# A looped expert program on TensorE, and a third kind of token block of up to 32 tokens, in an fp32 diffusion step with a mixture of experts

## Chip, core and metric

The kernel runs on one core of one Trainium2 chip. The metric is device microseconds from the start to the end of one launch, as the median of several runs. Everything is fp32.

## What is computed

Two layers (DEPTH = 2) work on 384 tokens of 1,024 features: 128 context tokens and 256 latent ones. Each layer has a normalisation, one input projection, three parallel mixers (neighbourhood attention, a short gated convolution, differential attention), an output projection, and a mixture of 16 experts. Cut to the part that the change touches:

```python
def _moe(h, w_router, b_router, w1, w3, w2):
    scores = sigmoid(h @ w_router)
    # best of 4 groups, then the top 2 experts in it; gates = their scores, normalised
    ...
    a = jnp.einsum('bld,edf->blef', h, w1)      # d = 1024, f = 256, e = 16
    g = jnp.einsum('bld,edf->blef', h, w3)
    hid = jax.nn.silu(a) * g * gates[..., None]
    return jnp.einsum('blef,efd->bld', hid, w2)
```

So each token goes through two experts, 768 token rows per layer in all. Which experts get them is known only when the router has run. An expert's weights are 2,048 KB (w1 and w3, called "up" below) and 1,024 KB (w2, "down").

## The kernel before, in words

**Blocks.** VectorE (DVE) counts each expert's tokens, sorts the experts by that number, largest first, and cuts each one's tokens into blocks of 128. The last block of an expert is a *half* block if it has at most 64 tokens, else a full one. For the inputs here layer 0 has 13 active experts with 5 full and 10 half blocks, layer 1 has 9 active experts with 5 full and 8 half ones (10 full and 18 half in all). Of the 18 half blocks 15 have at most 32 tokens: 8 in layer 0, 7 in layer 1. The tables that DVE writes (`tabu`: each expert's first block, number of full blocks, kind of its last block; `is_half`: the kind of each block) are read by the other engines into registers, which steer branches.

**Weights.** SyncE (SP) loads the experts in the sorted order into four weight buffers (`BUFS` = 4), the up part first (L397), then the down part (L402), and leaves out experts without tokens.

**One block.** GpSimd (POOL) gathers the block's token rows from memory (L1633). TensorE (PE) transposes them (`tokens_T`, L616), ScalarE (ACT) copies the transposed tokens out (`tokens_out`, L1005). PE multiplies them by the up weights: `up_full_block` (L629) has 8 matmuls of 128 rows by 512 columns, `up_half_block` (L638) has two strips of 64 rows, each with 256 of the 512 columns, 16 matmuls that work in pairs. ACT takes the exponential of the a half (L1014), DVE makes silu(a)·g of it (L1508 to L1515), PE transposes that (`hidden_T_full` L646, `hidden_T_half` L651), ACT copies it out (L1025), PE multiplies by the down weights (`down_full_block` L659, `down_half_block` L670), and ACT copies the result out (L1041) and issues its stores to memory (L1046): one for a full block, two for a half one.

**Order on PE.** All of it is written out: 16 `stage`s per layer, one for each expert in the sorted order, inside the loop over the layers. A stage, in the order of its instructions: wait for the up weights and branch on the number of full blocks (L697); the up product of its first block (L629 or L638); the transposes of the next block's tokens (L616); three register loads from the table for the *next* stage (`expert_table`, L679); the down product of the *previous* block (`last_down`, L684 to L688, with L659 or L670); the transpose of its own hidden block (L646 or L651); then, behind several branches, further blocks of the same expert (loop L718, and L724 for a half block at the end). A stage without tokens branches around everything but the loads and `last_down`.

**Names for the prediction.** PEq is PE's sequencer, which reads the program, the branches and the register loads. A branch's row stands under its line with the operation COMPARE_BRANCH, a register load under TENSOR_LOAD.

Of the kernel before, what the change touches and what calls it, by code (L numbers as in the profile page):

```python
# [27 lines left out]
P = 128  # L28
# [13 lines left out]
HALF = 64  # L42

# [20 lines left out]
T_FIRST, T_ACTIVE, T_COUNT, T_START, T_LAST, T_NONE, T_END, T_FULL, T_WHO = 0, 1, 2, 3, 19, 20, 21, 37, 53  # L64
# [15 lines left out]
(C_ID, C_SWAP, C_COS, C_SIN, C_MASK, C_LT4, C_NUM, C_TOK, C_PREV, C_ROWS, C_HALF, C_UTRI, C_IOTA) = (  # L80
    0, 128, 256, 512, 768, 832, 848, 880, 892, 1148, 1168, 1176, 1304)
N_KEPT = 1176
N_CONST = 1432
# [70 lines left out]
def hybrid_step_kernel(nc, walls, experts_in, x_in, cond_in, cache_in, bias_in, conv_in, lam_in, lamc_in, gain_in,  # L154
# [7 lines left out]
    with ExitStack() as ctx:  # L162
# [64 lines left out]
        is_half = sb("is_half", [P, COLS], U32)  # L227
# [116 lines left out]
        hid2, silu2 = (v.rearrange("p (j f) -> p j f", j=2) for v in (hid, silu))  # L344
        psA, psB, psC, psD = (psum[:, 0:2, :].rearrange("p a b -> p (a b)"), psum[:, 2, :],
                              psum[:, 4:6, :].rearrange("p a b -> p (a b)"), psum[:, 6, :])
        psD_a, psD_g = (psD.rearrange("p (j v f) -> p j v f", j=2, v=2)[:, :, v, :] for v in range(2))
# [3 lines left out]
        passed = {e: sem(f"passed_{e}") for e in ("sp", "pe", "act", "pool")}  # L351
# [86 lines left out]
        def _(pe):  # L438
# [194 lines left out]
            def up_half_block(L, i, w):  # L633
# [18 lines left out]

            def down_full_block(after, w):
# [10 lines left out]
            def down_half_block(after, w):  # L664
# [10 lines left out]
            def expert_buffer(r):  # L675
                return expert_w[:, r % BUFS * EXPERT:(r % BUFS + 1) * EXPERT]

            def expert_table(r):
                load = lambda at, low, high: pe.value_load(tabu[0:1, at + r:at + r + 1], min_val=low, max_val=high)  # L679
                return load(T_START, 1, BLOCKS * DEPTH + 1), load(T_FULL, 0, TILES), load(T_END, 0, 2)  # L680

            def last_down(L, r, end, after):

                with pe.If(end > 0):  # L684
                    pe.wait_ge(down_in[r % BUFS], (L * (E // BUFS) + r // BUFS + 1) * 16)
                    with pe.If(end > 1):
                        down_half_block(after, expert_buffer(r))
                    with pe.Else():  # L688
                        down_full_block(after, expert_buffer(r))
                    stop_here(pe, "pe")  # L690

            def stage(L, r, table, end_before):

                start, full_blocks, end = table
                w = expert_buffer(r)
                pe.wait_ge(up_in[r % BUFS], (L * (E // BUFS) + r // BUFS + 1) * 16)
                with pe.If(full_blocks > 0):  # L697
                    up_full_block(L, start, w)
                with pe.Else():
                    with pe.If(end > 0):  # L700
                        up_half_block(L, start, w)
                    stop_here(pe, "pe")
                with pe.If(end > 0):
                    tokens_T(L, start + 1)
                    stop_here(pe, "pe")
# [3 lines left out]
                with pe.If(end > 0):  # L709
                    with pe.If(full_blocks > 0):  # L710
                        hidden_T_full(start)
                    with pe.Else():
# [1066 lines left out]
```

## Time and profile before

| what | value |
|---|---|
| median of 3 runs | 1068.98 us (1068.83 to 1070.32) |
| the profiled execution | 1068.16 us |
| its span (first to last instruction) | 1066.3 us |
| mean granted TensorE clock | 0.886 |
| PE busy | 800.7 us (75%) |
| DVE busy | 345.6 us (32%) |
| ACT busy | 213.9 us (20%) |
| expert stages of layer 0 | 347.4 to 528.3 us |
| expert stages of layer 1 | 872.6 to 1021.4 us |

A granted clock of 1.00 is TensorE's upper level (2.4 GHz), 0.50 the lower one (1.2 GHz). In the rows below "issue" as the releaser of an idle stretch means that the engine waited for nothing that the profile shows; for PE this is time in which its sequencer had not yet handed out the next matmul. A matmul of one block appears as several records (a half block's up product as 32, its down product as 8, the eight token transposes as 8).

### The profile page before, as it was taken

What the parts mean: (1) busy time and instruction counts of PE and PEld (TensorE: products, weight loads), DVE (VectorE), ACT (ScalarE), POOL (GpSimd) and SP (SyncE); (2) the same over time, 40 slices, a digit from 0 to 9 for tenths busy, and PEclk for the clock granted to TensorE, in tenths of its full rate; (3) what the DMA queues carried; (4) which work ended last, traced back from release to release, by engine and by line L of the source; (5) the groups of instructions that cost most, each with busy time, mean ns of one, the idle gap of its engine ahead of it and who ended that gap; (6) DMA issues with size and microseconds to landing.
All of it is one profiled execution on the core that took longest, in us unless ns stands there. A gap on an engine that the chain in (4) does not pass through costs nothing.

```text
span 1066.3 us, 14079 instructions
## 1 busy us (share of the span) xinstructions
PE 800.7 (75%) x4044; PEld 514.3 (48%) x4044; DVE 345.6 (32%) x756; ACT 213.9 (20%) x513; POOL 123.0 (12%) x181
## 2 busy tenths in 40 slices
PE   4899998789980797867509999977899528987810
PEld 2675554457860353534208655544577514454500
DVE  1102103842757122111064021046527642221126
ACT  1310003542010122222124000044510001222210
POOL 0310100010120010012044000000001110011021
PEclk9999998999975799989758999989999559998965
DMA  9952493783254977897275422328420368569441
GB/s 379 367 219 87 161 415 136 282 354 118 88 209 177 356 242 271 339 386 285 63 286 220 157 80 79 118 70 322 193 79 11 129 241 340 192 220 349 164 142 63
DMA packets 39840, 223.63 MB, mean 210 GB/s; under 512 B 5008, under 2 KB 5840, under 8 KB 22832
## 3 DMA queue, kind: packets, MB, share of 16 engines
q1 hardware_dynamic: 19008, 155.50, 37.6%
q0 software_dynamic: 12240, 50.22, 13.3%
q10 hardware_dynamic: 8480, 16.33, 4.3%
q8 instruction: 81, 1.33, 0.5%
q14 instruction: 31, 0.25, 0.1%
HBM read 194.70 MB, written 27.33 MB: 208 GB/s over the span
## 4 chain that ended last, share of the span: by engine, by line
PE 60%; DVE 13%; issue 10%; DMA 5%; PEld 5%; ACT 3%; PEldq 2%; POOL 1%; ACTq 1%; POOLq 0%; DVEq 0%; SPq 0%
PE psum L499 18%; PE psum L629 7%; PE psum L638 7%; PE psum L496 6%; PE psum L584 4%; PE psum L670 3%; PE psum L659 3%; PEld psum L584 3%; DMA big<-in_weights 3%; PE psum L616 3%; PE psum L448 2%; PE psum L604 2%; DMA shared<-moe_rows,ridx 1%; DVE mxs L1211 1%; PE psum L462 1%
## 5 line engine op out<-in xcount | busy, mean ns | idle before, releaser
L499 PE MATMUL psum<-big 128*128 128x384 f32 x576 | 190.9, 488 | 2.7 <-issue 2.7
L499 PEld LDWEIGHTS psum<-big 128*128 128x128 f32 x576 | 108.6, 190 | 78.6 <-issue 8.3
L638 PE MATMUL psum<-big,shared 128*64 128x256 f32 x576 | 77.4, 428 | 33.3 <-issue 33.3
L1508 DVE TENSOR_SCALAR shared<-shared 128x128 f32<-128x128 f32 (+1 forms) x28 | 7.0, 251 | 258.1 <-ACT shared L1014 258.1
L584 PE MATMUL psum<-big 128*128 128x256 f32 x384 | 83.9, 380 | 2.0 <-ACT big L951 1.8
L629 PE MATMUL psum<-big,shared 128*128 128x512 f32 x160 | 79.6, 656 | 6.3 <-issue 4.0
L584 PEld LDWEIGHTS psum<-big 128*128 128x128 f32 x384 | 72.6, 190 | 12.9 <-issue 3.2
L638 PEld LDWEIGHTS psum<-big,shared 128*64 128x64 f32 x576 | 51.9, 155 | 54.7 <-issue 41.4
L496 PE MATMUL psum<-big 128*128 128x256 f32 x288 | 68.9, 400 | 7.6 <-DMA big<-in_weights 3.9
L448 PE MATMUL psum<-const,big 128*128 128x128 f32 x160 | 31.4, 308 | 51.4 <-ACT big L841 28.0
L496 PEld LDWEIGHTS psum<-big 128*128 128x128 f32 x288 | 57.1, 201 | 18.1 <-ACT big L848 7.5
L462 PE MATMUL psum<-big,condT 128*32 128x256 f32 x768 | 49.6, 393 | 20.6 <-DMA big<-in_weights 15.8
L448 PEld LDWEIGHTS psum<-const,big 128*128 128x128 f32 x160 | 19.6, 162 | 75.5 <-issue 63.9
L629 PEld LDWEIGHTS psum<-big,shared 128*128 128x128 f32 x160 | 32.8, 210 | 47.5 <-issue 44.5
L616 PE MATMUL psum<-const,shared 128*128 128x128 f32 x240 | 35.2, 292 | 19.4 <-DMA shared<-h_rows,gcol 19.4
L670 PE MATMUL psum<-big,shared 128*64 128x512 f32 x144 | 38.2, 652 | 15.3 <-issue 11.9
L1193 DVE TENSOR_TENSOR wide<-psum,const 128x256 f32<-128x256 f32 x16 | 6.8, 425 | 131.0 <-PE psum L511 131.0
L462 PEld LDWEIGHTS psum<-big,condT 128*32 128x32 f32 x768 | 30.7, 113 | 36.6 <-issue 25.1
L1005 ACT ACTIVATE shared<-psum 128x1024 f32<-128x1024 f32 x30 | 30.7, 1025 | 78.2 <-PE psum L616 77.7
L616 PEld LDWEIGHTS psum<-const,shared 128*128 128x128 f32 x240 | 31.0, 194 | 31.3 <-DMA shared<-h_rows,gcol 19.6
L1630 POOL COPY gcol<-gidx 128x1 uint32 x30 | 5.7, 189 | 293.3 <-PE psum L616 230.7
L920 ACT ACTIVATE big<-psum,mxs 128x384 f32<-128x384 f32 (+1 forms) x72 | 36.1, 507 | 11.6 <-issue 5.9
(217 smaller groups left out, 912.6 us busy)
## 6 DMA issues: line engine op xcount, KB each, us to landing
big<-in_weights SPq DMA_DIRECT2D x80, 1024.0 KB, 6.9
big<-in_experts SPq DMA_DIRECT2D x22, 2048.0 KB, 11.4
big<-in_experts SPq DMA_DIRECT2D x22, 1024.0 KB, 8.6
moe_rows<-ln_b POOLq DMA_DIRECT2D x3, 3584.0 KB, 25.4
moe_rows<-shared ACTq DMA_DIRECT2D x20, 256.0 KB, 5.9
moe_rows<-shared ACTq DMA_DIRECT2D x36, 128.0 KB, 6.8
ln_b<-in_ln POOLq DMA_DIRECT2D x4, 1024.0 KB, 6.3
gate_b<-mod_rows POOLq DMA_DIRECT2D x4, 1024.0 KB, 7.3
```

Source lines behind the costliest of these rows:

```text
L448: ins = pe.transpose(out[:, k * P:(k + 1) * P], src(k), ident)
L462: ins = pe.matmul(out[32 * g:32 * g + 32, :], condT[:, k, :], w[n][:, k, :], start=(k == 0), stop=(k == KC - 1), skip_group_check=True)
L496: ins = pe.matmul(bank(name)[:, 0:256], hT[:, k, part * P:(part + 1) * P], w[piece][:, k, :], start=(k == 0), stop=(k == KC - 1))
L499: ins = pe.matmul(bank(name)[:, 0:T], w[piece][:, k, part * P:(part + 1) * P], hT[:, k, :], start=(k == 0), stop=(k == KC - 1))
L584: ins = pe.matmul(y[:, 256 * n:256 * n + 256], mix[:, k, t * P:(t + 1) * P], w[:, k, :], start=(k == 0), stop=(k == KC - 1), skip_group_ch ...
L616: ins = pe.transpose(psA[:, k * P:(k + 1) * P], xg[b].rearrange("p (a k) -> p a k", k=KC)[:, :, k], ident)
L629: ins = pe.matmul(psD, xT[:, k * P:(k + 1) * P], w[:, 2 * DE * k:2 * DE * k + 2 * DE], start=(k == 0), stop=(k == KC - 1))
L638: ins = pe.matmul(psD[HALF * j:HALF * j + HALF, 0:DE], xT[:, k * P:k * P + HALF], w[:, 2 * DE * k + DE * j:2 * DE * k + DE * j + DE], star ...
L659: ins = pe.matmul(psC[:, 512 * n:512 * n + 512], hidT[:, k * P:(k + 1) * P], w[:, UP + D * k + 512 * n:UP + D * k + 512 * n + 512], start= ...
L670: ins = pe.matmul(psC[HALF * n:HALF * n + HALF, 0:512], hidT[:, HALF * k:HALF * k + HALF], w[:, UP + D * k + 512 * n:UP + D * k + 512 * n ...
L920: ins = act.activation(probs[:, i % 3, m, 0:nk], src, ACT.Exp, bias=mxs[:, i % 3, m:m + 1], accum_out=rsum[:, i % 3, m:m + 1])
L1005: act.activation(xT, psA, copy).then_inc(xT_ready, 1)
```

## The change

1. PE's expert program becomes a loop over four turns; a turn holds one stage for each weight buffer. The table is read with a register as index. Each stage reads its own four numbers at its start (a fifth read stands at the start of a turn), and all blocks of an expert go through one inner loop.
2. A third kind of block, *quarter*, holds up to 32 tokens: four strips of 32 rows, each with a quarter of the weight columns. The experts are counted, sorted and cut by quarters (32 tokens) in place of halves.
3. The columns of w1 and w3 are interleaved in quarters, so that full and half blocks are read through other views.
4. ACT and DVE branch over three kinds in place of two. A quarter block has four stores in place of two.

The expert program of PE has 430 instructions per stage before and 487 after; 16 stages per layer are written out before, 4 after.

```diff
+            def up_quarter_block(L, i, w):
+                pe.wait_ge(xT_ready, i + L + 1)
+                pe.wait_ge(hid_ready, i)
+                for k in range(KC):
+                    for j in range(4):
+                        ins = pe.matmul(psD[QUART * j:QUART * j + QUART, 0:P], xT[:, k * P:k * P + QUART],
+                                        w[:, 2 * DE * k + P * j:2 * DE * k + P * j + P],
+                                        start=(k == 0), stop=(k == KC - 1), skip_group_check=True)
+                ins.then_inc(up_full, 1)
...
+            def down_quarter_block(after, w):
+                pe.wait_ge(hidT_ready, after)
+                pe.wait_ge(yo_ready, after)
+                for k in range(2):
+                    for n in range(4):
+                        ins = pe.matmul(psC[QUART * n:QUART * n + QUART, 0:256], hidT[:, QUART * k:QUART * k + QUART],
+                                        w[:, UP + D * k + 256 * n:UP + D * k + 256 * n + 256],
+                                        start=(k == 0), stop=(k == 1), skip_group_check=True)
+                ins.then_inc(down_full, 1)
...
-            def stage(L, r, table, end_before):
-                start, full_blocks, end = table
-                w = expert_buffer(r)
-                pe.wait_ge(up_in[r % BUFS], (L * (E // BUFS) + r // BUFS + 1) * 16)
...
-                following = expert_table(r + 1) if r < E - 1 else None
-                if r:
-                    last_down(L, r - 1, end_before, start)
...
+            def stage(L, turn, q, end_before):
+                loads = L * (E // BUFS) + turn
+                start, end = table(turn, T_START + q, 1, BLOCKS * DEPTH + 1), table(turn, T_END + q, 0, 3)
+                blocks, full_blocks = table(turn, T_BLOCKS + q, 0, TILES), table(turn, T_FULL + q, 0, TILES)
+                w = expert_buffer(q)
...
+                pe.wait_ge(up_in[q], loads * 16 + 16)
+                with pe.If(end > 0):
+                    with pe.Fori(0, blocks) as j:
+                        i = start + j
+                        with pe.If(full_blocks - j > 0):
+                            up_full_block(L, i, w)
+                        with pe.Else():
+                            with pe.If(end > 2):
+                                up_quarter_block(L, i, w)
+                            with pe.Else():
+                                up_kind(L, i, w)
+                            stop_here(pe, "pe")
+                        tokens_T(L, i + 1)
+                        with pe.If(j > 0):
+                            pe.wait_ge(down_in[q], loads * 16 + 16)
+                            down_full_block(i, w)
+                        with pe.Else():
+                            down_before()
+                            stop_here(pe, "pe")
...
-                table, end = expert_table(0), None
-                for r in range(E):
-                    table, end = stage(L, r, table, end)
+                with pe.Fori(0, E // BUFS) as turn:
+                    end = table(turn, T_END - 1, 0, 3)
+                    for q in range(BUFS):
+                        end = stage(L, turn, q, end)
...
-                    with act.If(half_block > 0):
-                        stored(512, 2)
-                    with act.Else():
-                        stored(D, 1)
+                    by_kind(kind, lambda: stored(D, 1), lambda: stored(512, 2), lambda: stored(256, 4))
...
-                link(tt(grid(0, E, 6), cols(tokens, 6),
+                link(tt(grid(0, E, 12), cols(tokens, 12),
...
+                link(ts(grid(1, 1, E), quarts.rearrange("p (u e) -> p u e", u=1), 0.0, None, ALU.is_gt))
+                link(dve.tensor_reduce(tab[:, T_ACTIVE:T_ACTIVE + 1], pair[:, 1, 0:E], AX.X, ALU.add))
...
-    up = np.stack([w1.reshape(DEPTH, E, P, KC, 2, P), w3.reshape(DEPTH, E, P, KC, 2, P)], axis=5)
+    up = np.stack([w1.reshape(DEPTH, E, P, KC, 4, DE // 4), w3.reshape(DEPTH, E, P, KC, 4, DE // 4)], axis=5)
```

Before, on PE, the three loads of the next stage's numbers (L679) stand between the transposes of the next block's tokens (L616) and the down product of the previous block (L684 and on):

```order
L616 MATMUL psum<-const,shared 128x128 x7
L622 UNCONDITIONAL_BRANCH
L703 UNCONDITIONAL_BRANCH
L679 TENSOR_LOAD tabu
L679 ISA x2
L679 TENSOR_LOAD tabu
L679 ISA x2
L679 TENSOR_LOAD tabu
L679 ISA x2
L684 COMPARE_AND_BRANCH
L686 COMPARE_AND_BRANCH [waits down_in0]
L670 MATMUL psum<-big,shared 64x512 [waits yo_ready,hidT_ready]
```

They come behind matmuls that were handed out before them.

Now, on PE, the four loads (L709) stand at the start of a stage, behind the hidden transpose and the end of the inner loop of the stage before (L764 closes the part of the stage before that runs where that stage has no tokens), and ahead of the wait for the up weights (`up_in1`):

```order
L764 UNCONDITIONAL_BRANCH
L709 ISA
L709 TENSOR_LOAD tabu
L709 ISA x3
L709 TENSOR_LOAD tabu
L709 ISA x3
L709 TENSOR_LOAD tabu
L709 ISA x3
L709 TENSOR_LOAD tabu
L709 ISA x2
L736 COMPARE_AND_BRANCH [waits up_in1]
```

The loads have moved from behind the up product and the token transposes to a place ahead of the up product, with one more load and one more register instruction for each.

The up products on PE as they stand now, in the same stage: full (L630), quarter (L649) and half (L639), of which a block takes one:

```order
L739 COMPARE_AND_BRANCH
L627 ISA
L630 MATMUL psum<-big,shared 128x512 [waits hid_ready,xT_ready]
L630 MATMUL psum<-big,shared 128x512 x7
L739 UNCONDITIONAL_BRANCH
L742 COMPARE_AND_BRANCH
L645 ISA
L649 MATMUL psum<-big,shared 32x128 [waits hid_ready,xT_ready]
L649 MATMUL psum<-big,shared 32x128 x31
L742 UNCONDITIONAL_BRANCH
L635 ISA
L639 MATMUL psum<-big,shared 64x256 [waits hid_ready,xT_ready]
```

A block of up to 32 tokens goes from 16 matmuls of 64x256 to 32 of 32x128; its down product goes from 4 of 64x512 to 8 of 32x256 (L700).


## Rows read from the trace of the kernel before

**Rows 1.** The view by windows, expert stages of both layers; columns in its first line.
```profile
core 0: us, PE busy (x) PEld busy (x) DVE busy (x) ACT busy (x) POOL busy (x), PEclk, DMA share, GB/s
347.40:528.30 180.90, 143.07 (x668) 77.81 (x668) 32.00 (x60) 36.32 (x60) 20.88 (x37) 0.91 0.76 284
872.60:1021.40 148.80, 125.25 (x570) 67.06 (x570) 28.48 (x52) 31.96 (x52) 13.78 (x24) 0.91 0.65 239
```
**Rows 2.** Groups by line, PE, 428 to 528 us: busy, mean ns, idle before.
```profile
L638 PE MATMUL psum<-big,shared 128*64 128x256 f32 x288 | 40.6, 444 | 21.1 <-issue 21.1
L670 PE MATMUL psum<-big,shared 128*64 128x512 f32 x72 | 19.2, 654 | 8.6 <-issue 8.6
```
**Rows 3.** The same view, 938 to 1022 us.
```profile
L638 PE MATMUL psum<-big,shared 128*64 128x256 f32 x256 | 33.1, 417 | 11.7 <-issue 11.7
L670 PE MATMUL psum<-big,shared 128*64 128x512 f32 x64 | 17.1, 656 | 6.7 <-ACT shared L1025 3.4 <-issue 3.3
```
**Rows 4.** The chain from 996 to 1022 us: start, length, what; one half stage.
```profile
998.77 3.67 PE psum L638 x32
1002.44 1.09 PE psum L616 x8
1003.53 0.18 issue
1003.71 1.94 PE psum L670 x8
1005.65 0.26 PE psum L651
1005.91 0.86 issue
1006.77 3.67 PE psum L638 x32
```
**Rows 5.** The chain from 448 to 460 us, and (last row) from 470 to 493 us.
```profile
455.02 4.29 issue
...
487.15 4.52 issue
```
**Rows 6.** Line L697 on PE's sequencer, 428 to 528 us: ns min/median/max, first and last start.
```profile
L697 PEldq COMPARE_BRANCH  x10: 208/214/4070, 436.3 to 525.4; - x10
```
**Rows 7.** The page's queues: packets, MB; PE's instruction stream is q8.
```profile
q8 instruction: 81, 1.33, 0.5%
```
**Rows 8.** DMA from 873 to 1021 us: PE's instruction stream; from 347: loading of experts.
```profile
q8 instruction: 16, 0.26, 0.7%
...
big<-in_experts SPq DMA_DIRECT2D x11, 2048.0 KB, 12.2
```
**Rows 9.** Line L679 (the table loads of PE), 998 to 1006 us: ns, first and last start.
```profile
L679 PEldq TENSOR_LOAD <-tabu x3: 300/301/308, 1001.4 to 1002.7; - x3
L679 PEldq FUSED_REGOPS  x3: 146/146/151, 1001.7 to 1003.1; - x3
L679 PEldq SEQ_ASSERT  x3: 18/18/18, 1001.9 to 1003.3; - x3
```
**Rows 10.** The same line, 428 to 528 us.
```profile
L679 PEldq TENSOR_LOAD <-tabu x30: 296/306/982, 431.5 to 523.5; - x30
```
**Rows 11.** Groups of the page, whole span: busy, mean ns, idle before.
```profile
L638 PE MATMUL psum<-big,shared 128*64 128x256 f32 x576 | 77.4, 428 | 33.3 <-issue 33.3
L462 PE MATMUL psum<-big,condT 128*32 128x256 f32 x768 | 49.6, 393 | 20.6 <-DMA big<-in_weights 15.8
L670 PE MATMUL psum<-big,shared 128*64 128x512 f32 x144 | 38.2, 652 | 15.3 <-issue 11.9
```
**Rows 12.** ACT from 1008 to 1026 us: start, length, operation; the layer's last blocks.
```profile
1015.27 1.26 ACTq L1046 DMA_DIRECT2D moe_rows<-shared  x2
1017.22 0.28 ACT L1025 ACTIVATE shared<-psum 128x128 f32<-128x128 f32 x1 [2.21 <-issue]
1022.35 1.15 ACTq L1046 DMA_DIRECT2D moe_rows<-shared  x2
```
**Rows 13.** Windows of two neighbouring half stages; columns as in Rows 1.
```profile
480.01:491.67 11.66, 6.96 (x49) 4.33 (x50) 1.75 (x4) 2.45 (x5) 1.15 (x2) 1.00 1.00 413
491.67:501.08 9.41, 8.64 (x49) 5.37 (x50) 1.75 (x4) 1.90 (x3) 1.76 (x4) 0.82 0.32 130
```
**Rows 14.** Waits from 428 to 528 us: who waited for what; total, times, longest.
```profile
DVE shared L1508 <- ACT shared L1014: 80.2, 9, 12.1
...
ACT shared L1014 <- PE psum L638: 34.6, 8, 8.0
```

More of the change, by code:

```diff
@@ L651, in hidden_T_half, with hidden_T_quarter @@
                 pe.transpose(psB[:, 0:P], hid[:, 0:P], ident).then_inc(hidT_full, 1)
+            def hidden_T_quarter(i):
+                pe.wait_ge(hid_ready, i + 1)
+                strips = ident.rearrange("p (k w t) -> p w k t", k=2, w=2)
+                for n in range(2):
+                    ins = pe.matmul(psB[HALF * n:HALF * n + HALF, 0:HALF].rearrange("p (k t) -> p k t", k=2),
+                                    hid[:, 0:HALF], strips[:, n, :, :], start=True, stop=True, skip_group_check=True)
+                ins.then_inc(hidT_full, 1)
             def down_full_block(after, w):
@@ L684, in last_down, with expert_buffer, table @@
+            def expert_buffer(q):
+                return expert_w[:, q * EXPERT:(q + 1) * EXPERT]
+            def table(turn, at, low, high):
+                return pe.value_load(tabu[0:1, bass.ds(turn * BUFS + at, 1)], min_val=low, max_val=high)
+            def last_down(q, loads, end, after):
                 with pe.If(end > 0):
-                    pe.wait_ge(down_in[r % BUFS], (L * (E // BUFS) + r // BUFS + 1) * 16)
-                    with pe.If(end > 1):
-                        down_half_block(after, expert_buffer(r))
+                    pe.wait_ge(down_in[q], loads * 16)
+                    with pe.If(end > 2):
+                        down_quarter_block(after, expert_buffer(q))
@@ L731, in stage, with down_before @@
                     stop_here(pe, "pe")
-                return following, end
+            def stage(L, turn, q, end_before):
[3 more added lines that the diff above has]
+                w = expert_buffer(q)
+                def down_before():
+                    last_down((q - 1) % BUFS, loads + (q > 0), end_before, start)
+                pe.wait_ge(up_in[q], loads * 16 + 16)
[5 more added lines that the diff above has]
+                        with pe.Else():
+                            with pe.If(end > 2):
+                                up_quarter_block(L, i, w)
[6 more added lines that the diff above has]
+                            down_full_block(i, w)
+                        with pe.Else():
+                            down_before()
+                            stop_here(pe, "pe")
+                        with pe.If(full_blocks - j > 0):
+                            hidden_T_full(i)
+                        with pe.Else():
+                            with pe.If(end > 2):
+                                hidden_T_quarter(i)
+                            with pe.Else():
+                                hidden_T_half(i)
+                            stop_here(pe, "pe")
+                        stop_here(pe, "pe")
+                    stop_here(pe, "pe")
+                with pe.Else():
+                    down_before()
+                    stop_here(pe, "pe")
+                return end
@@ L1007, in block_kind, with by_kind, up_exps, exps_of @@
                 def block_kind(j):
[L1008 to L1011 removed]
+                    return act.value_load(kind_of[0:1, bass.ds(j, 1)], min_val=0, max_val=2)
+                def by_kind(kind, full, half, quarter):
+                    with act.If(kind > 1):
+                        quarter()
+                    with act.Else():
+                        with act.If(kind > 0):
+                            half()
+                        with act.Else():
+                            full()
+                        stop_here(act, "act")
+                def up_exps(i, kind):
+                    def exps_of(u):
                         act.wait_ge(up_full, i + 1)
                         act.wait_ge(hid_ready, i)
[L1014 to L1021 removed]
+                        act.activation(silu_u[:, 0:u, :], psD_a[:, 0:u, :], ACT.Exp, scale=-1.0).then_inc(up_exp, 1)
+                    by_kind(kind, lambda: exps_of(4), lambda: exps_of(2), lambda: exps_of(1))
+                def hidden_out(i, kind):
                     def copied(n):
```

149 lines of the change are left out of this document (55 added, 94 removed).

## Prediction

> **What bounds the kernel now.** I read first the view by windows, to see how large the changed part is. The two expert stretches last 180.9 and 148.8 us, and PE is busy in 143.1 and 125.3 of them [rows 1]. DVE and ACT are each busy under 37 us in either, so PE or what feeds it sets the pace. The reader should then ask what fills PE's 61 idle microseconds. The groups by line say it for the half blocks: ahead of the up and down products PE idles 29.7 us in nine stages of layer 0 [rows 2] and 18.4 us in eight of layer 1 [rows 3], nearly all put down to "issue", that is to PE's own sequencer. DVE and ACT wait for PE there and not the other way: DVE's first step waits for ACT's exponential, and that for PE's up product [rows 14]. Weights are not the limit either: they land in 12.2 us at the median [rows 8] and are asked for several stages ahead.
>
> The chain shows what an undisturbed half stage is made of [rows 4]: up 3.67, token transposes 1.09, a gap of 0.18, down 1.94, hidden transpose 0.26, a gap of 0.86, and the next up starts 8.00 us after the last. The gaps sum to 1.04. In other stages the gap ahead of the up product is 4.29 or 4.52 [rows 5], and in the same stretch one branch of L697 took 4.07 us where the median is 0.21 [rows 6]. I read those long branches as the sequencer waiting for its program: each of the 81 packets of the instruction queue carries 1.33 MB / 81 = 16.4 KB [rows 7], and a taken branch can jump past what has been brought. That is an inference; no row names the releaser. 17 half stages at 1.04 us of gap are 18 us, and 48 were idle, so some **30 us** are such stalls (29.7 + 18.4 - 17.7).
>
> **The change, part by part.**
>
> *Table loads.* The three loads of a stage take 1.9 to 2.0 us on the sequencer (first start 1001.4, last piece 1003.3 [rows 9]), 0.65 us each. In rows 4 they lie inside the 998.77 to 1003.53 in which PE is working on the up product and the token transposes, and so cost nothing. Now four of them stand between the hidden transpose and the up product. What was handed out before them is a hidden transpose of 0.26 us, and the next up product, its exponential and DVE's gate all queue behind them. With one more register instruction each (0.15 [rows 9]) that is 4 x 0.80 = 3.2, less 0.3 of cover: 2.9 us. There are 22 stages with tokens: 22 x 2.9 = **+64 us**. Bounds: if the loads overlapped but for the 0.30 of each, 4 x 0.30 - 0.3 = 0.9, +20 us; if each took the 0.98 of rows 10 in place of 0.30, 5.6, +124 us. I take the middle value, since the median in the busy stretch is also 0.31 [rows 10].
>
> *Quarter blocks.* 15 of the 18 half blocks become quarter ones. A half block's up product costs 77.4 / 18 = 4.30 us and its down product 38.2 / 18 = 2.12, averaged over clocks [rows 11]. The down product in four strips has half the columns: 1.06. The up product in four strips has 64 records of 128 columns. The nearest row is L462, the same four strips of 32 rows but with 256 columns: 49.6 / 768 = 65 ns each, 64 of them 4.1 us [rows 11]. If the columns set it, half of that, 2.1; if the number of records does, all 4.1. I take 2.2, because L638 with half as many records needs about the same 4.3 us for as many columns, so columns seem to set both. Gain per block 2.1 + 1.06 = 3.16, times 15 = **-47 us** (between -19 and -48).
>
> The Trainium skill, "TensorE: Matmul & The Clock Gate", section "Wait — 56ns, not 53.3ns?", says that with hardware decode off a matmul costs some 62 ns to issue however small it is. By it the up product would be 64 x 62 ns = 4.0 us and the gain of this part about -20 us. L462's 65 ns does not refute it, which is why that rival stands below.
>
> *Stores.* A quarter block has four store issues in place of two; two take 1.15 to 1.26 us on ACT [rows 12]. Inside a layer ACT's idle time hides them. At a layer's end they do not: the hidden copy ahead of the last down product stands behind one set, and the last block's stores are a second. 2 x 1.15 x 2 layers = **+4.6 us**.
>
> *Tables on DVE.* The compare over twice as many columns and about two more small steps per layer, ahead of the first gather that PE waits for: some 0.25 us each, **+1 us**. ACT's and DVE's third branch costs tenths, hidden in DVE's wait of 80 us [rows 14]. The number of blocks, gathers and bytes of weights stays.
>
> *The loop itself.* Whether it removes the 30 us of stalls is the open question. In the kernel before each stretch of program is run once per layer, so no row shows what happens when PE jumps back a long way. I put it at nothing: a jump back that must fetch the program again costs a stall like those of rows 5 (4.3 - 0.9 = 3.4 us, three per layer, +20 us at worst), and inside a turn the stages still jump over the blocks they don't need. If the loop's program stays in place, all 30 us go.
>
> The Trainium skill, "Runtime: NRT & Kernel Launch", section "Instruction fetch mechanics", says that PE holds 2,048 instructions, filled in order in blocks of 256, and that a taken branch outside what is held forces a fetch. By its size the loop of 4 x 487 instructions would just fit, by its order of filling it may not. The page's rule on branches speaks against the loop. The instruction queue's 16 packets in the second expert stretch [rows 8] will tell.
>
> **Sum.** -47 + 64 + 4.6 + 1 + 0 = +22.6. The profiled execution took 1068.2 us, 0.8 below the median of the runs, so the forecast is 1068.2 + 22 = **1090 us**: a quarter stage is 8.00 - 3.0 + 2.9 + the stalls as they are, and the six stages of long experts and the three half ones have the loads without a gain. With the terms' spread (stalls 10 us either way, loads 8) it lies between 1074 and 1104.
>
> **Rivals.**
>
> *A: the loop's program stays in place* (faster). Then gaps of 4.29 and 4.52 us [rows 5] fall to the branches and the loads. 30 us of stalls go: 1090 - 30 = 1060, and 1048 to 1070 with the loads' spread. It decides from the point where 24 of the 30 us are gone; below that the loads win. For it: the stalls sit on single branches [rows 6], and a loop brings only a quarter of the instructions. Against: no row shows a page of program used twice. Chance 0.27, of which 0.23 is faster and 0.04 within the bound.
>
> *B: a colder TensorE.* Of two neighbouring half stages, the one after the long gap of 4.52 had a granted clock of 0.82 and PE busy 8.64 us, the other 1.00 and 6.96 [rows 13]. If gaps of 4 to 5 us stand in every stage, the lower level (1.2 GHz) could hold in most quarter stages: +1.7 x 15 = +26, 1116 us. Against: some gaps of over 3 us were followed by full clock. Chance 0.14.
>
> *C: the quarter's up product is no shorter than the half's*, since the records set it. Then 4.1 in place of 2.2, 15 x 1.9 = +29: 1119 us. Chance 0.08.
>
> *D: the parts cancel*, for instance half of the stalls gone and the loads overlapped: 1068. Chance 0.05.
>
> **How the numbers follow.** The forecast has 0.46, A 0.27, B 0.14, C 0.08, D 0.05. A measurement of this kernel can tell about 0.2% (2 us) from no change. Faster takes A's 0.23 and 0.02 of D; within the bound lie A's 0.04 and D's 0.03; slower is the rest, 0.68. The range leaves out the lower part of A and the upper part of B and C, about a tenth each: 1056 to 1116. The likeliest case alone has 1074 to 1104.
>
> **What would show it.** Right: in the chain a gap of 4 us or more ahead of each up product, the four loads (L709) inside it, and an up product of about 2 us. The instruction queue tells the loop: as many packets as before or more in an expert stretch if it is fetched again, clearly fewer if it stays. A is right if no branch of PE takes over 1 us after the first turn. B is right if the granted clock in the quarter stages falls below 0.8. C is right if L649's 64 records take over 3.5 us at full clock. The prediction fails if the stages' period falls below 9 us, or if the loads turn out to lie beside other work.

## The result, and the profile after

| what | before | after |
|---|---|---|
| median | 1068.90 us | 1152.42 us (1150.76 to 1157.09, 4 runs) |
| ratio, 95% interval | | 1.0793 (1.0750 to 1.0836) |
| span of the profiled execution | 1066.3 us | 1149.0 us |
| mean granted TensorE clock | 0.886 | 0.843 |

The change is 7.9% slower: the direction that was forecast, but beyond the range's upper end of 1116. The view by windows of the changed kernel, over its two expert stretches and the tail (columns as in rows 1), says where the 82.7 us of span lie:

```profile
349.30:572.00 222.70, 137.64 (x1012) 82.97 (x1012) 27.47 (x60) 33.93 (x60) 20.74 (x37) 0.78 0.62 227
916.30:1096.80 180.50, 114.90 (x871) 69.01 (x871) 24.53 (x52) 29.91 (x52) 13.73 (x24) 0.82 0.53 193
1096.80:1149.00 52.20, 0.00 (x0) 0.00 (x0) 23.74 (x24) 3.83 (x4) 10.64 (x12) 0.50 0.28 97
```

Against [rows 1] the stretches are 41.8 and 31.7 us longer. PE is busy 15.8 us less in the two together (252.5 in place of 268.3), so its idle time grew by 89 us. The tail after the last down product is 7.3 us longer (it was 1066.3 - 1021.4 = 44.9 us). Layer 0's stretch, whose first token transposes wait for the first gather, starts 1.9 us later.

The chain of the changed kernel (start, length, what) shows three quarter up products (L649), and between the first and the second of them the end of a turn:

```profile
484.75 4.65 issue
489.40 3.64 PE psum L649 x64
493.04 1.46 PE psum L617 x8
494.50 1.00 PE psum L700 x16
495.77 12.38 issue
508.15 3.31 PE psum L649 x64
511.46 1.09 PE psum L617 x8
512.54 1.00 PE psum L700 x16
513.54 0.27 PE psum L668 x4
513.81 5.23 issue
519.04 3.64 PE psum L649 x64
```

The down product is as short as hoped (1.00 us), the up products are not (3.31 to 3.64 us), and each stage has a gap of 4.7 to 5.2 us ahead of the up product, where [rows 4] had 0.86, and the end of a turn one of 12.4. The groups of the page for the quarter and the full up products; L649 has 15 of the 18 blocks of L638 in [rows 11]:

```profile
L649 PE MATMUL psum<-big,shared 128*32 128x128 f32 x960 | 49.9, 394 | 92.1 <-issue 92.1
L630 PE MATMUL psum<-big,shared 128*128 128x512 f32 x160 | 87.2, 707 | 25.5 <-issue 25.5
```

15 quarter up products are preceded by 92.1 us of idle time. They take 49.9 / 15 = 3.33 us on average. Two ran at the upper clock (2.4 GHz) and took 1.95 us each, with gaps of 2.6 and 0.4 us ahead of them; the other 13, behind gaps of 4.3 us or more, took 3.27 to 3.64 us at a granted clock of 0.50 to 0.58, so at the lower level (1.2 GHz) for most or all of their time. The full ones (L630) took 87.2 us, where the same products took 79.6 before.

The branch at the end of a turn, L860, in the expert stretches (ns min/median/max):

```profile
L860 PEldq COMPARE_BRANCH  x6: 76/3611/6426, 445.3 to 1074.5; - x6
```

Of its six executions there the five that jump back with work waiting took 3.6, 6.4, 3.4, 5.4 and 3.7 us, 22.5 us in all; one that falls through took 0.08. The table loads stand in the gap as expected: between 484 and 490 us, in a gap of 4.65 us, all four of one stage:

```profile
L709 PEldq TENSOR_LOAD <-tabu x4: 298/307/311, 485.4 to 487.8; - x4
L709 PEldq SEQ_ASSERT  x4: 18/18/18, 486.1 to 488.3; - x4
```

From 485.4 to 488.3 they take 2.9 us. The queues of the second turn of layer 0 (449 to 495 us) have no packet of PE's stream (q8) at all, those from 495 to 560 us (last row), the third turn and the start of the fourth, have 12:

```profile
q1 hardware_dynamic: 1047, 11.51, 63.5%
q0 software_dynamic: 432, 1.57, 10.0%
q10 hardware_dynamic: 923, 1.44, 8.3%
q14 instruction: 1, 0.01, 0.0%
...
q8 instruction: 12, 0.20, 1.2%
```

So the loop's program stayed in place for one turn and was brought again in others. In the tail PE walks through seven empty stages of layer 1. DVE's last operation stands 39.4 us behind the last down product (1136.2 - 1096.8), much as before (1061.3 - 1021.4 = 39.9), but the last branches of PE's walk now end later:

```profile
L713 PEldq COMPARE_BRANCH  x7: 225/2947/4401, 1101.9 to 1147.2; - x7
```

### The profile page after: what moved, and what is told of

It is laid out like the page before. It is cut to its first block, busy times and chain, and to the rows that moved or that the text cites. A ratio compares the mean times of both kernels' runs of the same rounds, so it can differ in the third digit from the quotient of the medians.

```text
span 1149.0 us, 15954 instructions
## 1 busy us (share of the span) xinstructions
PE 784.2 (68%) x4689; PEld 521.2 (45%) x4690; DVE 338.8 (29%) x760; ACT 208.9 (18%) x513; POOL 122.8 (11%) x181
## 4 chain that ended last, share of the span: by engine, by line
PE 54%; issue 17%; DVE 12%; DMA 5%; PEld 4%; ACT 2%; PEldq 2%; ACTq 1%; POOL 1%; POOLq 0%; DVEq 0%; SPq 0%
PE psum L500 16%; PE psum L630 8%; PE psum L497 6%; PE psum L649 4%; PE psum L585 4%; PE psum L678 3%; PEld psum L585 3%; PE psum L617 3%; DMA big<-in_weights 3%; PE psum L449 2%; PE psum L605 2%; PE psum L700 1%; PE psum L639 1%; DMA shared<-moe_rows,ridx 1%; DVE mxs L1249 1%
## 5 line engine op out<-in xcount | busy, mean ns | idle before, releaser
L649 PE MATMUL psum<-big,shared 128*32 128x128 f32 x960 | 49.9, 394 | 92.1 <-issue 92.1
L1550 DVE TENSOR_SCALAR shared<-shared 128x64 f32<-128x64 f32 (+2 forms) x28 | 6.5, 234 | 341.3 <-ACT shared L1061 341.3
L630 PE MATMUL psum<-big,shared 128*128 128x512 f32 x160 | 87.2, 707 | 25.5 <-issue 25.5
L649 PEld LDWEIGHTS psum<-big,shared 128*32 128x32 f32 x960 | 44.7, 162 | 94.3 <-issue 94.3
L585 PEld LDWEIGHTS psum<-big 128*128 128x128 f32 x384 | 72.6, 190 | 12.9 <-issue 3.2
L630 PEld LDWEIGHTS psum<-big,shared 128*128 128x128 f32 x160 | 35.6, 229 | 71.7 <-issue 71.7
L449 PE MATMUL psum<-const,big 128*128 128x128 f32 x160 | 31.6, 310 | 52.2 <-ACT big L878 28.8
L617 PE MATMUL psum<-const,shared 128*128 128x128 f32 x240 | 38.7, 312 | 19.5 <-DMA shared<-h_rows,gcol 19.1
L617 PEld LDWEIGHTS psum<-const,shared 128*128 128x128 f32 x240 | 33.8, 197 | 30.6 <-DMA shared<-h_rows,gcol 19.4
L1061 ACT ACTIVATE shared<-psum 128x64 f32<-128x64 f32 (+2 forms) x28 | 8.0, 287 | 205.5 <-PE psum L649 92.2
```

What stands on the lines that cost most here:

```text
L449: ins = pe.transpose(out[:, k * P:(k + 1) * P], src(k), ident)
L585: ins = pe.matmul(y[:, 256 * n:256 * n + 256], mix[:, k, t * P:(t + 1) * P], w[:, k, :], start=(k == 0), stop=(k == KC - 1), skip_group_ch ...
L617: ins = pe.transpose(psA[:, k * P:(k + 1) * P], xg[b].rearrange("p (a k) -> p a k", k=KC)[:, :, k], ident)
L630: ins = pe.matmul(psD, xT[:, k * P:(k + 1) * P], w[:, 2 * DE * k:2 * DE * k + 2 * DE], start=(k == 0), stop=(k == KC - 1))
L649: ins = pe.matmul(psD[QUART * j:QUART * j + QUART, 0:P], xT[:, k * P:k * P + QUART], w[:, 2 * DE * k + P * j:2 * DE * k + P * j + P], star ...
```

## The experiments

The table has the median, the length of the two expert stretches, and the sum of PE's branches of over 0.4 us inside them, which I call stalls, from each profiled execution; "program" is the number of PE's instructions per stage in the program's listing where the stages are written out, or of the whole loop. The ratios are to the kernel before, with their 95% intervals.

| kernel | median us | ratio | stretches us | stalls us | program |
|---|---|---|---|---|---|
| before | 1067.5 to 1069.5 | 1 | 180.9 + 148.9 | 31 | 430 |
| after | 1152.4 | 1.079 (1.075 to 1.084) | 222.7 + 180.5 | 42 | loop of 2,030 |
| turns written out | 1124.4 | 1.054 (1.049 to 1.058) | 207.5 + 174.9 | 25 | 488 |
| loop, no quarters | 1178.2 | 1.106 (1.098 to 1.113) | 240.7 + 194.7 | 32 | loop of 2,030 |
| fillers | 1158.2 | 1.084 (1.079 to 1.089) | 225.1 + 184.1 | 59 | loop of 2,090 |
| loop to last active | 1149.0 | 1.076 (1.071 to 1.080) | 224.5 + 181.2 | 46 | loop of 2,030 |
| loop, loads behind | 1155.4 | 1.081 (1.075 to 1.087) | 221.5 + 175.7 | 72 | loop of 2,540 |
| quarters written out | 1116.1 | 1.045 (1.040 to 1.050) | 202.3 + 165.5 | 74 | 612 |
| loads twice | 1204.0 | 1.127 (1.122 to 1.133) | 250.8 + 200.1 | 23 | 500 |
| before, loads ahead | 1099.1 | 1.031 (1.026 to 1.036) | 197.6 + 162.7 | 11 | 430 |
| short stage | 1038.9 | 0.976 (0.971 to 0.980) | 160.9 + 141.5 | 6 | 304 |
| full and quarter | 1061.6 | 0.996 (0.993 to 0.998) | 170.3 + 151.4 | 15 | 390 |
| short loop | 1064.2 | 0.997 (0.994 to 0.999) | 176.8 + 152.6 | 0.4 | loop of 1,280 |
| short loop, quarters | 1061.9 | 0.994 (0.992 to 0.997) | 172.8 + 149.0 | 0 | loop of 1,640 |

What the long branches wait for can be read from the traces, which hold the time of every packet. In the 14 kernels of the table 133 branches inside the expert stretches took over 1 us, and 126 of them end 1.2 to 1.7 us after a packet of PE's instruction queue has landed (the other seven 0.8 to 2.1 us after one). Of the 4,202 branches of under 0.3 us only 6% do. All but one of the 133 end with no semaphore's signal, so it isn't the weights that they wait for. A stall is thus the sequencer waiting for its program.

### Taking the change apart

**The loop away, the rest left.**

```diff
-                with pe.Fori(0, E // BUFS) as turn:
+                for turn in range(E // BUFS):
...
-                return pe.value_load(tabu[0:1, bass.ds(turn * BUFS + at, 1)], min_val=low, max_val=high)
+                return pe.value_load(tabu[0:1, turn * BUFS + at:turn * BUFS + at + 1], min_val=low, max_val=high)
```

> The four turns of PE's loop are written out; each stage still reads its four numbers at its start. Theory 1 (the loads in front of the up product, the jumps back, a colder clock and PE's walk through empty stages each took a part): the jumps back go (the six in the trace of the change took 3.4 to 6.9 us each, five of them, 22.5 us, ahead of stages with work), but forward stalls come back towards those of the kernel before (29 us in place of 18), so 1152 falls by 10 to 20, to some 1135 to 1142. Rival (the loop is nearly all of it): 1100 or less. Rival (the quarter blocks are it): within 4 us of 1152.

1124.4, 28 us less than the change; more than theory 1 said, far less than the rival. The stretches give 15.2 and 5.6 us, the tail 6.3. So the loop as built costs 28 us, and the other 56 are there without it.

**The quarter blocks away, the loop left.**

```diff
                 link(ts(kind, kind, -1.0, 0.0, ALU.add, ALU.max))
+                link(ts(kind, kind, 1.0, None, ALU.min))
```

> The loop stays, but no block is of the third kind: blocks of up to 32 tokens are half blocks again. Theory 1: the gaps ahead of the up products stay at 4.5 to 5.5 us and the jumps back stay; the up products return to 3.7 to 6 us and the down products to 2 to 3.7, so the time rises by 15 to 40 us, to 1167 to 1192. Rival (the quarter blocks cool the clock and are the loss): 1110 to 1130.

1178.2, 26 us slower, as theory 1 said. Where every stage reads its numbers first, the quarter blocks are worth 26 us; the prediction had 47. The windows of its stretches have the same matmul records as the kernel before [rows 1], 668 and 570:

```profile
349.30:590.00 240.70, 162.79 (x668) 85.27 (x668) 31.99 (x60) 36.29 (x60) 20.82 (x37) 0.78 0.58 213
933.10:1127.80 194.70, 136.35 (x570) 72.53 (x570) 28.46 (x52) 31.94 (x52) 13.78 (x24) 0.81 0.50 183
```

For the same work PE is busy 299.1 us in place of 268.3, 30.8 more, at a granted clock of 0.78 and 0.81 in place of 0.91. That is what the colder TensorE costs in PE's time. Against this run the change's PE is busy 46.6 us less (252.5).

**Matmuls to keep TensorE's clock up.**

```diff
+                    for n in range(4):
+                        pe.matmul(psum[:, 3, :], ident, const[:, 0:512], start=True, stop=True, skip_group_check=True)
                     stop_here(pe, "pe")
```

> Four matmuls whose result nobody reads (128x128 by 128x512, fp32) are added at the end of each stage with tokens, so that TensorE works while its sequencer reads the four numbers. If the colder clock costs what the trace suggests (an up product of 3.64 us at the lower level and 1.95 at the upper one, in some 12 of 15 quarter stages, and 8.6 to 10.2 in place of 7.1 in six full blocks): granted clock near 1 in the expert stages and 20 to 30 us less, 1122 to 1132. If the clock is only a companion of the gaps: within 5 us of 1152. If the fillers stand in the way of the next up product: 1160 to 1180.

The clock rose (0.876 from 0.843), and the groups by line of the whole span show the quarter and full products quicker:

```profile
L630 PE MATMUL psum<-big,shared 128*128 128x512 f32 x160 | 77.0, 637 | 11.7 <-issue 11.7
L649 PE MATMUL psum<-big,shared 128*32 128x128 f32 x960 | 37.0, 318 | 54.4 <-issue 54.4
```

That is 10.2 and 12.9 us less of work, and the time is 1158.2, not lower. The stage grew by 16 instructions, the instruction queue carried 103 packets in place of 89, and the stalls rose from 42 to 59 us. What the clock is worth in time is not isolated by this run.

**The walk cut short.**

```diff
-                with pe.Fori(0, E // BUFS) as turn:
+                active = pe.value_load(tabu[0:1, T_ACTIVE:T_ACTIVE + 1], min_val=1, max_val=E)
+                turns = (active + (BUFS - 1)) // BUFS
+                with pe.Fori(0, turns) as turn:
...
```

> The loop over the turns ends with the turn of the last expert that has tokens: in layer 1 three turns in place of four, so PE walks through 3 empty stages in place of 7. Theory 1 (PE's walk, and no longer DVE and the output, ends the kernel): 6 to 8 us less, 1144 to 1146. Rival (the tail is set by DVE and the output as before): no change.

The profiled tail is 45.1 us in place of 52.2, so PE's walk did end the kernel. The median fell by 3.4 us only, short of what was expected and with intervals that overlap; in the profiled execution the stretch between the layers was 7 us longer than in the change's (351.6 against 344.3 us), which I did not follow up.

### The place of the loads

**In the loop, behind the up product.** The stage of the kernel before, with the third kind added, inside the loop. Here and in the next run the rest behind full blocks is a half block again.

```diff
...
+                    numbers = expert_table(turn, 0)
+                    for q in range(BUFS):
+                        numbers, end = stage(L, turn, q, numbers, end, (turn, q + 1) if q < BUFS - 1 else None, True)
...
```

> The loop and the third kind of block stay; inside a turn the numbers of the next stage are read behind the token transposes, as in the kernel before, and only the first stage of a turn reads its own at its start. (The rest of an expert with full blocks is a half block again: one block of 28.) Theory 1 (the loads ahead of the up product cost some 2.5 to 3 us in each of 22 stages, of which 17 now have them beside other work): 35 to 50 us less than 1152, 1102 to 1117. Rival (the loads are hidden by something else, and the gaps are branches): 1140 to 1155.

1155.4: a miss.

**Written out, with the quarter blocks:**

```diff
...
+                numbers, end = expert_table(0, 0), None
+                for r in range(E):
+                    turn, q = divmod(r, BUFS)
+                    numbers, end = stage(L, turn, q, numbers, end, divmod(r + 1, BUFS) if r + 1 < E else None, r > 0)
...
```

> The kernel before with the third kind of block alone: 16 stages written out, the numbers of the next stage read behind the token transposes. Theory 1: the gap ahead of an up product is that of the kernel before (1 us and the forward stalls), and a block of up to 32 tokens gains up to 2.7 us of TensorE; but TensorE's sequencer, with a branch more and the loads no longer fully covered by a shorter up product, gives some of it back: 1045 to 1065. Against the first run (1124, loads ahead of the up product) this is the price of the loads' place: 60 to 80 us. Rival (quarter blocks lose by themselves, by a colder clock): 1070 to 1090.

1116.1: a miss by 50 us, and outside the rival too. Two branches, over the whole span, show what was not in either theory:

```profile
L738 PEldq COMPARE_BRANCH  x40: 70/195/4962, 425.7 to 1105.8; - x40
...
L735 PEldq COMPARE_BRANCH  x38: 65/210/5987, 348.6 to 1102.3; - x38
```

Single branches last up to 5 or 6 us. Both kernels have a longer program than any other of their form (612 instructions per stage, and a loop of 2,540), and their stalls are 74 and 72 us. I read this as the loads' cost gone and the program's length in its place. The tails grew too, to 55.9 and 60.5 us, as PE's walk takes longer.

**The loads twice**, on the written-out turns:

```diff
+                for at, high in ((T_START, BLOCKS * DEPTH + 1), (T_END, 3), (T_BLOCKS, TILES), (T_FULL, TILES)):
+                    table(turn, at + q, 0, high)
```

> The first run (turns written out, four loads at the start of each stage) with the same four numbers read a second time there: 16 x 4 loads more per layer, 88 of them in stages with tokens. Theory 1: each of these costs its 0.65 us on the path, 88 x 0.65 = 57 us, and the walk through the empty stages grows by 2.6 us each and ends the kernel: 1124 + 57 to 75 = 1180 to 1200. Rival (PE hardly waits for the loads): 1124 to 1140.

1204.0, 80 us more. The stretches grew by 43.3 and 25.2 us for 88 loads, 0.78 us each, of which 0.06 is a colder TensorE (busy 5.3 us longer); the tail by 14.4. A load ahead of the up product costs all its time, which in the change was 0.73 us (2.9 / 4).

**The one edit on the kernel before**, with the length of the program unchanged:

```diff
-                start, full_blocks, end = table
+                start, full_blocks, end = expert_table(r)
...
-                following = expert_table(r + 1) if r < E - 1 else None
...
```

> The kernel before with one edit: each stage reads its own three numbers at its start, ahead of its up product, in place of the next stage's behind the token transposes. The program has the same length. If the place of the loads costs what they take (3 x 0.65 = 1.95 us in each of 22 stages, less 0.2 of cover): 1068 + 35 to 43 = 1103 to 1111. Rival (the time they take is given back, because the program that follows arrives meanwhile): 1070 to 1085.

1099.1: between the two theories, and the views show both at work. PE's waits ahead of the half up product, whole stretch, are

```profile
PE psum L638 <- issue: 51.2, 17, 4.6
```

where they were 33.3 us [rows 11], but L697, whose longest execution in the stretches of before was 4.6 us, is down to

```profile
L697 PEldq COMPARE_BRANCH  x32: 69/216/937, 349.6 to 1049.0; - x32
```

Stalls fell from 31 to 11 us. I read this so: while the sequencer reads the table, the program that it will jump to arrives. By that the move costs about 31 + 20 = 51 us and 20 came back. Of the 51, 13 are a colder TensorE (PE busy 281.3 us in place of 268.3, with the same records); the 38 left are 1.7 us in each of 22 stages.

### The length of the program

**A shorter stage.** From the kernel before, the part for a half block behind full ones is out.

```diff
-                    with pe.If(full_blocks > 0):
-                        with pe.If(end > 1):
-                            up_half_block(L, start + full_blocks, w)
-                            tokens_T(L, start + full_blocks + 1)
-                            down_full_block(start + full_blocks, w)
-                            hidden_T_half(start + full_blocks)
-                        stop_here(pe, "pe")
...
                 link(stt(half_last, blocks, 2.0, by_rank, ALU.mult, ALU.subtract))
+                link(stt(half_last, blocks, 1.0, half_last, ALU.is_le, ALU.mult))
```

> The kernel before with a shorter program: the part of a stage for a half block behind full blocks is taken out (304 instructions per stage in place of 430), and such a rest (two blocks here) is a full block. If PE's stalls come from the length of program that it passes through: the forward stalls (29 us in the trace of before) fall to 10 to 18, two blocks cost 5 us more each, 1055 to 1066. Rival (length plays no part): 1076 to 1080.

1038.9: faster than both kernels, 2.4% under the kernel before (interval 2.0 to 2.9%), and better than expected. The windows of its two stretches, and two stages of its chain:

```profile
345.10:506.00 160.90, 139.41 (x653) 75.44 (x653) 33.11 (x60) 36.89 (x60) 20.74 (x37) 0.95 0.83 321
849.20:990.70 141.50, 125.80 (x555) 66.90 (x555) 29.61 (x52) 32.53 (x52) 13.72 (x24) 0.95 0.67 253
```
```profile
439.96 3.67 PE psum L638 x32
443.63 1.09 PE psum L616 x8
444.72 0.06 issue
444.78 1.94 PE psum L670 x8
446.72 0.26 PE psum L651
446.98 0.42 issue
447.40 3.67 PE psum L638 x32
```

PE is busy about as long as before (265.2 us against 268.3, with two half blocks now full) in stretches 27 us shorter, at a granted clock of 0.95 in place of 0.91. Its stalls are 6 us. A stage of half blocks takes 7.44 us here.

**Full and quarter blocks only**, the quarter in the place of the half: the same stage with `up_quarter_block`, `hidden_T_quarter` and `down_quarter_block`, and, on DVE, lines by which what is no quarter block is a full one: 14 full and 14 quarter blocks here, where the short stage has 12 full and 16 half ones.

```diff
                 link(ts(kind, kind, -1.0, 0.0, ALU.add, ALU.max))
+                link(ts(kind, kind, 2.0, 2.0, ALU.is_ge, ALU.mult))
+                link(stt(kind, blocks, 1.0, kind, ALU.is_le, ALU.mult))
```

> The stage of the run before (written out, the next stage's numbers read behind the token transposes) with the quarter block in place of the half one: two kinds, full and quarter, 390 instructions per stage; four blocks that were half ones are full. If the length of program is what made the quarter blocks lose in the sixth run (612 instructions per stage, 1116): 1050 to 1075. Rival (quarter blocks lose by themselves): above 1095.

1061.6, as expected of the length: 54 us faster than the longer form with all three kinds, within half a per cent of the kernel before, but 23 us slower than the short stage with half blocks. PE is busy 6 us less than there (259.2), in spite of the two more full blocks. Its chain has the arriving program inside one product, between two of its matmuls; a packet of the instruction queue landed 1.5 us before the product goes on:

```profile
486.00 1.94 PE psum L649 x61
487.94 3.25 issue
491.19 0.64 PE psum L649 x3
```

A second such gap, of 3.75 us, stands at 972.1 us. With these two its stalls are 21.5 us against 6.2, 15.3 of the 19.3 us by which its stretches are longer than those of the short stage.

**The short stage as a loop.**

```diff
...
+                with pe.Fori(0, E // BUFS) as turn:
+                    end = pe.value_load(tabu[0:1, bass.ds(turn * BUFS + (T_END - 1), 1)], min_val=0, max_val=2)
+                    table = expert_table(turn, 0)
+                    for r in range(BUFS):
+                        table, end = stage(L, turn, r, table, end)
...
```

> The short stage of the run before last as a loop over the weight buffers: some 1,280 instructions in the loop in place of 2,030 in the change. The numbers are read behind the token transposes except for the first stage of a turn (four loads at its start, 7 turns with tokens). If a loop that short stays in place (the change ran its second turn in layer 0 without a fetch): no branch over 1 us after the first turn, few packets of program in the expert stretches, 1050 to 1070. If each jump back is a stall whatever the length: 3.5 to 6.5 us at six jumps, 1085 to 1105.

1064.2, and the loop of 1,280 instructions stays in place. The branch at its end in the whole span, and behind it the instruction queue from 348 to 526 us:

```profile
L819 PEldq COMPARE_BRANCH  x8: 76/207/232, 427.0 to 1039.4; - x8
```
```profile
q8 instruction: 5, 0.08, 0.2%
```

No jump back took over 0.24 us, and five packets served all of layer 0's experts, where [rows 8] had 16 in layer 1 alone. It is still 25 us slower than the same stage written out: seven turns with work begin with four loads ahead of the up product (7 x 4 x 0.78 = 22 us, an estimate by the seventh run's figure).

**The short loop with quarter blocks**, some 1,640 instructions, with the blocks of the full-and-quarter run:

```diff
-                        up_half_block(L, start, w)
+                        up_quarter_block(L, start, w)
...
```

> The short loop (e11) with the quarter block in place of the half one: about 1,640 instructions in the loop in place of 1,280. If the quarter block lost 23 us against the half one in the written-out form (1061.6 against 1038.9) because its longer program arrives late, and this loop still stays in place: no stalls of program, and 1050 to 1066, not above the short loop with half blocks (1064). If it lost because the sequencer hands out 128 instructions in place of 64 for it, and TensorE cools: 1072 to 1088. If the loop no longer stays in place: jumps back of 3.5 us or more and 1085 to 1110.

1061.9, no stall, and six packets from 349 to 523 us:

```profile
q8 instruction: 6, 0.10, 0.2%
```

With the program in place the quarter blocks no longer lose 23 us against the half ones: the two are level (2 us apart, and the intervals 0.992 to 0.997 and 0.994 to 0.999 overlap), though PE is busy 24 us less with them (253.1 against 277.2). So most of what they lost written out is the arrival of their longer program.

## Why the prediction was wrong

**Where it was right.** PE's sequencer bounds the expert stretches; the loads, moved ahead of the up product, lie bare (2.9 us in the stage looked at, from 485.4 to 488.3 us, as forecast); the loop's program is brought again, and the rule of the Trainium skill that spoke against the loop, "Runtime: NRT & Kernel Launch", section "Instruction fetch mechanics" (a taken branch to a target outside what is held forces a fetch), agrees with the trace: L860's 3.4 to 6.4 us. The up product in four strips is set by its columns, not by its records: 1.95 us at the upper clock, where the prediction took 2.2, and 3.64 at the lower one. Rival C (no shorter than a half block's) is out. The 62 ns per matmul of the Trainium skill, "TensorE: Matmul & The Clock Gate", section "Wait — 56ns, not 53.3ns?", which it gives for hardware decode off, did not bind here, counted by the trace's records: 1.95 us / 64 is 30 ns. No run shows how that setting stands.

**The step that failed first** is "*Quarter blocks* ... times 15 = -47 us", put on the path in full, with a colder TensorE kept out of the sum as rival B. The blocks' work was sized right: PE is busy 46.6 us less with them than in the second run. But that run's PE had already become 30.8 us slower than before at the same work, behind the gaps that the loads and the jumps leave, so of the 47 only 15.8 are left against the kernel before; rival B had put +26 on this. And not all of PE's time is the kernel's: against the second run the stretches shrink by 32.2 us only, since PE's idle time grows by 14.4, and the median falls by 26. With the program in place and the loads mostly hidden the quarter blocks win nothing clear (1061.9 against 1064.2), and written out they lose 23 us (1061.6 against 1038.9): an up product has 128 instructions in place of 64, matmuls and weight loads together, and the longer program arrives late.

Rival B (a colder TensorE) thus happened beside the forecast case and not in place of it. The argument against it, "some gaps of over 3 us were followed by full clock", is not what the trace of before shows: of the 15 idle stretches of PE of over 3 us behind the kernel's start, each was followed by the lower level (0.50), at the latest within the first product behind it.

**The second** is "*The loop itself* ... I put it at nothing", with +20 us as the worst. The loop costs 28 us (the first run): 22.5 us of jumps back, against which the written-out form has some 6 us more of forward stalls, then 6.3 us in the tail, and one register instruction more for each load. The prediction said that no row shows a long jump back. No row did, but the trace of before had one, at the end of the loop over the layers, of 6.30 us:

```profile
L743 PEldq COMPARE_BRANCH  x2: 76/3189/6302, 540.6 to 1062.0; - x2
```

The walk through empty stages was not in the sum at all: it ends the kernel 7.3 us late, as the cut walk shows in its tail of 45.1 us. In the second run, with the same loop, the walk is over before the rest of the tail is, which is 43.7 us there, so this term is not a fixed one.

**The third** is the pair of loads and stalls, which were added as if they did not touch each other. "*Table loads* ... **+64 us**" is about what the loads take (88 of them cost 68.5 us in the seventh run), but on the kernel before the same move, with three loads, is worth 31 us, and 20 us of stalls vanish with it. In the same way the kernels with the loads hidden got stalls of 72 and 74 us.

The parts do not add: 56 us without the loop, 28 for the loop; inside the 56 the loads cost, the quarters gain and the program's length takes back, each depending on the other two. No run isolates the +4.6 us of the stores. Rival A did not happen in the change, whose loop is brought again; in the short loops (1,280 and 1,640 instructions) it did, with 0 to 0.4 us of stalls.

The prediction called its reading of the long branches an inference. The packets bear it out, and so do the kernels: stalls go with the number of instructions per stage (304, 390, 430, 612: 6, 15, 31, 74 us, written out with the loads hidden) and vanish where the instruction queue carries five or six packets.

## What to carry to other kernels

Where an engine's sequencer sets the pace, count the instructions that a stage passes over, also those of branches it does not take: 126 fewer per stage were worth 2.4% here. A loop whose program does not stay in place pays for its jumps back, and the one that stayed was still 25 us behind the same stage written out. A value that steers a stage is best read beside earlier work and not at the stage's head, where its time lies bare and the gap can cool TensorE. A cheaper matrix product that needs more instructions can lose. And a rival that can happen together with the forecast case belongs in the sum.

## What was not expected of the hardware

- A loop of some 2,030 instructions kept its program for one turn (no packet from 449 to 495 us) and was brought again in the next (12 packets from 495 to 560 us); loops of 1,280 and 1,640 instructions kept theirs in all turns. The Trainium skill, "Runtime: NRT & Kernel Launch", section "Instruction fetch mechanics", gives 2,048 instructions for PE, which these runs do not contradict; the Trainium skill's remark in the same section that the instruction memory is only two blocks (32 KiB in blocks of 16 KiB) does not fit PE, by the runs with five and six packets.
- Jumping back to a program that is no longer there costs between 3.4 and 6.9 us in the changed kernel (the longest in the tail), and up to 8.3 us in the run with fillers.
- A stalled branch goes on 1.2 to 1.7 us after its packet has landed (126 of 133 of over 1 us).
